# A decoder step on one core: the first two weight units behind three norms multiply the unrooted stream

**Profile.** How to read it: one execution, slowest core, us unless ns; L and a number is a source line. 1 busy time by engine, 2 the same in 40 slices (tenths; PEclk the granted TensorE clock), 3 DMA queues, 4 the chain that set the end, 5 groups by cost and what they waited for, 6 DMA issues and landing times.

```text
span 3126.6 us, 49177 instructions
## 1 busy us (share of the span) xinstructions
PE 2976.7 (95%) x19358; PEld 2782.6 (89%) x19358; DVE 1389.6 (44%) x2015; ACT 870.7 (28%) x1464; POOL 1134.3 (36%) x567
## 2 busy tenths in 40 slices
PE   6999999899999999998999899989899999999996
PEld 4877789899999999997999766648899999999996
DVE  6455761643443444345103365642543434344345
ACT  3233440431221212123212255541340312122122
POOL 1322246333333333332333355534333333333331
PEclk8999999999999999999999899999999999999998
DMA  6776122111111111111534555583111111111111
GB/s 223 249 249 239 52 101 74 47 41 47 40 47 40 47 40 47 41 41 66 164 136 171 145 124 118 163 347 115 47 40 48 40 47 40 47 40 47 40 47 70
DMA packets 100218, 294.62 MB, mean 94 GB/s; under 512 B 15008, under 2 KB 16416, under 8 KB 99856
## 3 DMA queue, kind: packets, MB, share of 16 engines
q1 hardware_dynamic: 86368, 243.53, 23.6%
q10 hardware_dynamic: 13744, 49.61, 4.6%
HBM read 253.00 MB, written 40.10 MB: 94 GB/s over the span
## 4 chain that ended last, share of the span: by engine, by line
PE 45%; issue 28%; POOL 9%; DVE 2%; ACT 1%; DMA 1%; SPq 0%; POOLq 0%; ACTq 0%; DVEq 0%
PE PS L689 36%; POOL WH L625 5%; POOL WL L628 4%; PE PS L1002 2%; PE PS L985 2%; PE PS L969 1%; PE PS L970 1%; PE PS L707 1%; ACT PX L1430 1%; DMA KB<-in_cache_k 0%; PE PS L1016 0%; PE PS L1048 0%; DVE X L2059 0%; DMA Q<-logs 0%; PE PS L971 0%
## 5 line engine op out<-in xcount | busy, mean ns | idle before, releaser
L625 POOL TENSOR_TENSOR WH<-WRAW,ZERO 128x1024 fp32r<-128x1024 f32 x212 | 416.7, 1966 | 1751.8 <-ACTq L1135 1240.7
L689 PE MATMUL PS<-HH,WH 128*128 128x342 f32 (+1 forms) x3120 | 691.8, 330 | 11.4 <-ACT RI L1226 3.8
L689 PE MATMUL PS<-HH,WL 128*128 128x342 f32 (+1 forms) x3120 | 690.3, 329 | 0.0
L689 PE MATMUL PS<-HL,WH 128*128 128x342 f32 (+1 forms) x3120 | 690.0, 330 | 0.0
L689 PEld LDWEIGHTS PS<-HH,WH 128*128 128x128 f32 x3120 | 553.8, 189 | 20.6 <-issue 17.2
L628 POOL TENSOR_TENSOR WL<-WRAW,WH 128x1024 fp32r<-128x1024 f32 x212 | 550.4, 2596 | 16.6
L689 PEld LDWEIGHTS PS<-HL,WH 128*128 128x128 f32 x3120 | 555.3, 190 | 0.0
L689 PEld LDWEIGHTS PS<-HH,WL 128*128 128x128 f32 x3120 | 552.1, 189 | 0.0
L1828 DVE SCALAR_TENSOR_TENSOR FC<-FU,FCW,FC 128x1024 f32<-128x1024 f32 x96 | 240.2, 2502 | 569.8 <-ACT FC L1282 569.8
L689 PE MATMUL PS<-AH,WH 128*128 128x342 f32 (+1 forms) x1152 | 255.0, 329 | 6.9 <-DVE AL L1846 5.0
L1277 ACT ACTIVATE FU<-PS 128x1026 f32<-128x1026 f32 x96 | 98.8, 1029 | 562.9 <-PE PS L689 561.6
(11 more groups left out here) (264 smaller groups left out, 3518.3 us busy)
## 6 DMA issues: line engine op xcount, KB each, us to landing
WRAW<-in_wstream SPq DMA_DIRECT2D x212, 512.0 KB, 3.5
MS<-in_mod_w SPq DMA_DIRECT2D x96, 512.0 KB, 7.0
KB<-in_cache_k SPq DMA_DIRECT2D x32, 512.0 KB, 8.9
VB<-in_cache_v SPq DMA_DIRECT2D x32, 512.0 KB, 7.7
K<-k_split SPq DMA_DIRECT2D x48, 256.0 KB
Q<-q_split SPq DMA_DIRECT2D x48, 256.0 KB
out_kv<-STG ACTq DMA_DIRECT2D x16, 545.0 KB, 3.1
MU<-in_mod_w SPq DMA_DIRECT2D x16, 512.0 KB, 13.3
```

The lines of the kernel that those rows point to most:

```text
L625: pool.tensor_tensor(WH[:, u, :], WRAW[:, u, :], ZERO[:].broadcast_to([P, UNIT]), ALU.add).then_inc(hi.sem, 1)
L689: mm = pe.matmul(PS[:, o:o + hi - lo], lhs(n), rhs[:, k, lo:hi], start=first and n == 0 and m == 0, stop=last and n == len(kts) - 1 and m ...
```

**Starting point.**

| what | value |
|---|---|
| median of three runs | 3135.05 us (3131.7 to 3136.63) |
| the profiled execution's own time | 3128.05 us |
| its span in the profile | 3126.6 us |
| mean granted TensorE clock | 0.977 |
| TensorE matmul, busy | 2976.7 us (95%) |
| VectorE, busy | 1389.6 us (44%) |
| ScalarE, busy | 870.7 us (28%) |
| GpSimd, busy | 1134.3 us (36%) |

**Reference program.**

```python
def _modnorm(x, g, shift, scale):
    n = x * rsqrt(mean(x * x, axis=-1) + EPS) * g
    return n * (1.0 + scale)[:, None, :] + shift[:, None, :]

# per layer
hn = _modnorm(x, norm_mix_g, sh1, sc1);  x = x + (1 + g1) * mixer(hn)
hn = _modnorm(x, norm_ffn_g, sh2, sc2);  x = x + (1 + g2) * conv_ffn(hn)   # starts with hn @ w_up
# between the layers
hk = _modnorm(x, kv_norm_g, kv_shift, kv_scale);  proj = hk @ kv_w         # keys, values, forget logits
# at the end
y = _rmsnorm(x, final_norm_g)
```

**Change tried.** Behind norms 1, 2 and 4 the first two units no longer wait for the root. ScalarE rounds X times the scale to a raw high part and VectorE makes its low part, both placed where the earlier operands are no longer read. TensorE multiplies the two units by these (`raw_units`), with the square sums and the spreading of the root between the raw products, in PSUM columns from 3072 on. VectorE then multiplies the prompt's columns in PSUM by the root; the samples' columns and two columns that hold the shift are multiplied with the finished operand into the same bank, and ScalarE adds the resulting shift as a bias. The rooted operand HH, HL is still made for the third and later units, by `raw_norm`. Behind norm 2 the two first units are now keys, and the forget logits come after four units instead of two. At the start the conditioning is loaded first and alone on SyncE's queue, ten constants go to ScalarE's queue, and the table for lambda is computed after the first strip of the modulation.

```diff
+        def raw_units(n):
+            ...
+            for k in range(KT):
+                pe.wait_ge(raw_hi.sem, raw_hi.next())
+                high(0, k)
+                if k == 3:
+                    square_sums()
+            pe.wait_ge(free[1].sem, free[1].next())
+            for k in range(KT // 2):
+                high(1, k)
+                if k % 2:
+                    spread_two(k // 2)
+            for k in range(KT):
+                pe.wait_ge(raw_lo.sem, raw_lo.next())
+                mm = low(0, k)
+            mm.then_inc(S["raw_main"], 1)
+            for k in range(KT // 2):
+                low(1, k).then_inc(S["raw_used"], 1)
+            for k in range(KT // 2, KT):
+                if k == KT // 2 + 1:
+                    pe.wait_ge(samples_in.sem, samples_in.next())
+                    pe.wait_ge(S["raw_scaled"], 2 * RAW_ORDER.index(n) + 1)
+                    samples_and_shift(0)
+                high(1, k)
+                mm = low(1, k)
+                if k < KT - 1:
+                    mm.then_inc(S["raw_used"], 1)
+            mm.then_inc(S["raw_main"], 1)
+            samples_and_shift(1)
...
-            two_units()
-            up(GC - 1)
+            raw_units(n)
+            up(GC - 1, hn)
...
-        norm()
-        two_units()
+        raw_units(2)
+        unit_job(0, HH, HL, hn)
+        unit_job(1, HH, HL)
...
+        def raw_high(n, k, tile):
+            act.activation(HN[:, tile, 0:SEQ], X[:, k, 0:SEQ], ACT.Copy, scale=MOD[:, NORMS[n][1] + k, 0:1])\
+               .then_inc(S["raw_hi"], 1)
+        def shifted(u):
+            act.wait_ge(raw_shift.sem, raw_shift.next())
+            act.sem_inc(S["used_act"], 1)
+            act.wait_ge(raw_scaled.sem, raw_scaled.next())
+            o = SLOT[u] + 1024 + TC - 2 * PC
+            chain(act.activation(SHC[:], PS[:, o:o + 2], ACT.Copy))
+            act.activation(two_banks(u), two_banks(u), ACT.Identity, bias=SHC[:, 0:1])
+            act.activation(third_prompt(u), third_prompt(u), ACT.Identity, bias=SHC[:, 0:1]).then_inc(ready[u].sem, 1)
+        def raw_norm(n, beside):
+            ...
+            for k in range(KT):
+                act.wait_ge(S["raw_used"], (KT - 1) * RAW_ORDER.index(n) + min(raw_needed(n, k), KT - 1))
+                if raw_needed(n, k) == KT:
+                    act.wait_ge(S["raw_main"], 2 * RAW_ORDER.index(n) + 2)
+                act.wait_ge(tn.sem, tn.next())
+                act.activation(HH[:, k, 0:SEQ], (TQ if n == 2 else TN)[:, k % 2, 0:SEQ], ACT.Identity,
+                               bias=MOD[:, sh + k, 0:1]).then_inc(S["act_hi"], 1)
+                if k in beside:
+                    beside[k]()
...
+            raw_norm(n, {0: lambda: shifted(0), 1: lambda: first_up(0), 2: lambda: tap_out(0, 0),
+                         4: lambda: shifted(1), 5: lambda: first_up(1), 6: lambda: tap_out(0, 1)})
...
+        def raw_low(n, k, high, low):
+            dve.wait_ge(raw_hi.sem, raw_hi.next())
+            STT(HN[:, low, 0:SEQ], X[:, k, 0:SEQ], MOD[:, NORMS[n][1] + k, 0:1], HN[:, high, 0:SEQ].bitcast(F32),
+                ALU.mult, ALU.subtract).then_inc(S["raw_lo"], 1)
+        def rooted(n, u):
+            dve.wait_ge(S["raw_shift" if u else "raw_main"], 2 * RAW_ORDER.index(n) + u + 1)
+            TT(two_banks(u), two_banks(u), two(RS[:, 0:2 * PC]), ALU.mult)
+            TT(third_prompt(u), third_prompt(u), RS[:, 2 * PC:SEQ], ALU.mult).then_inc(S["raw_scaled"], 1)
+        def raw_norm(n, beside):
+            ...
+            lows(range(KT - 2, KT) if n == 2 else range(3))
+            variance(raw=True)
+            if n != 2:
+                lows((3,))
+            newton()
+            if n != 2:
+                lows(range(4, KT))
+            ...
+            rooted(n, 0)
+            scaled(n, 0)
+            scaled(n, 1)
+            for k in range(KT):
+                lowered(n, k)
+                if k in beside:
+                    beside[k]()
+                if k + 2 < KT:
+                    dve.wait_ge(los.sem, los.now())
+                    scaled(n, k + 2)
...
-        for dst, src in ((CT, "cT"), (MODB, "mod_b"), (NGAIN, "gains"), (ID, "ident"), (CQ, "mask"),
-                         (RGP, "rg_par"), (H0, "rg_h0"), (KVB, "kv_b"), (EA, "pick_head"), (BM, "req_rows"), (MQ, "pick_q")):
-            sp.dma_start(dst[:], I[src]).then_inc(S["consts"], 16)
+        sp.dma_start(CT[:], I["cT"]).then_inc(S["c_in"], 16)
...
         mod_rows(0)
         rms()
         mod_tiles(0)
+        lambda_tables()
         mod_rows(1)
```

More of the change, by code:

```diff
@@ L140, in chunk_ended, with raw_needed @@
     return 2 + a if b > a else None
+RAW_HI = {1: (0, 1, 2, 3, 4, 10, 11, 12), 2: tuple(range(KT)), 4: tuple(range(KT, 2 * KT))}
+RAW_LO = {1: (8, 9, 5, 6, 7, 13, 14, 15), 2: tuple(range(KT, 2 * KT)), 4: tuple(range(KT))}
+RAW_ORDER = (1, 2, 4)
+ROOT_ORDER = (3, 0, 1, 2)
+def raw_needed(n, k):
+    return max(r for r in range(KT) for t in (RAW_HI[n][r], RAW_LO[n][r]) if t in (k, KT + k)) + 1
 QUARTER = 273
@@ L157 @@
 LOGQ = TC // 4
+RAW_PIECES = ((0, PC), (PC, 2 * PC), (2 * PC, SEQ))
 class Count:
@@ L216, in trunk @@
     HL = at("HL", O_HN + KT * TB, [P, KT, T], F32R)
+    HN = at("HN", O_HN, [P, 2 * KT, T], F32R)
     w = Area(O_W, O_C)
@@ L240, in trunk @@
     TINY = c("TINY", [P, 1])
+    SHC = c("SHC", [P, 2])
     NM = c("NM", [P, 4])
@@ L397, in trunk @@
     names = """w_raw0 w_raw1 pool_hi split_done used_pe used_act used_dve ready0 ready1 free0 free1
-        mu0 mu1 mu2 mu3 mu4 mu5 mu6 mu7 ms0 ms1 ms2 ms3 ms4 ms5 mods_used consts filled sigmoid silu mods_row mods_turned mods_tile mods_done lam_exp sp_done x_in
+        mu0 mu1 mu2 mu3 mu4 mu5 mu6 mu7 ms0 ms1 ms2 ms3 ms4 ms5 mods_used c_in consts filled sigmoid silu mods_row mods_turned mods_tile mods_done lam_exp sp_done x_in
         act_sq dve_acc dve_var rs_root rs_rows rs_psum act_root hi_part act_his act_hi dve_tn dve_tns dve_lo act_self dve_self
+        raw_hi raw_lo raw_main raw_scaled raw_shift raw_used raw_smp sums_done
         rg_halo gate_w0 gate_w1 conv_free xc_ready act_tanh act_sqrt pair_free late_done hn_free
@@ L446, in third_bank, with third_prompt @@
         return PS[:, SLOT[slot] + 1024:SLOT[slot] + 1024 + TC - 2 * PC]
+    def third_prompt(slot):
+        return PS[:, SLOT[slot] + 1024:SLOT[slot] + 1024 + SEQ - 2 * PC]
     block = ctx.enter_context(nc.Block())
@@ L676, in _ @@
         act_chunk = Count(S["act_ready"], 1)
+        raw_hi, raw_lo, kept = Count(S["raw_hi"]), Count(S["raw_lo"]), Count(S["act_root"])
+        samples_in = Count(S["raw_smp"])
         def tiles(t, u):
@@ L745, in two_units, with part, high, low @@
                         mm.then_inc(ready[u], 1)
+        def raw_units(n):
+            def part(u, k, w_, x, tiles_of, first, last):
+                for c, (lo, hi) in enumerate(RAW_PIECES):
+                    o = SLOT[u] + 512 * c
+                    mm = pe.matmul(PS[:, o:o + hi - lo], w_[:, u, k * P:(k + 1) * P], HN[:, tiles_of[n][k], lo:hi],
+                                   start=first, stop=last)
+                return mm
+            def high(u, k):
+                part(u, k, WH, HN, RAW_HI, k == 0, False)
+                part(u, k, WL, HN, RAW_HI, False, False)
+            def low(u, k):
+                return part(u, k, WH, HN, RAW_LO, False, k == KT - 1)
+            def samples_and_shift(u):
+                o = SLOT[u] + 1024 + SEQ - 2 * PC
+                for k in range(KT):
+                    for w_, x in ((WH, HH), (WL, HH), (WH, HL)):
+                        mm = pe.matmul(PS[:, o:o + T - SEQ], w_[:, u, k * P:(k + 1) * P], x[:, k, SEQ:T], start=False,
+                                       stop=k == KT - 1 and x is HL, skip_group_check=True)
+                mm.then_inc(S["raw_shift"], 1)
+            def square_sums():
+                pe.wait_ge(acc.sem, acc.next(KT - 2))
+                acc.next(2)
+                for j in range(4):
+                    pe.matmul(PS[32 * j:32 * j + 32, 3072:3072 + QUARTER], ONES[:, 0:32],
+                              ACC[:, quarter(j):quarter(j) + QUARTER], start=True, stop=True, skip_group_check=True)
+                for u in range(2):
+                    pe.wait_ge(sq.sem, sq.next(1 if u else KT - 1))
+                    for j in range(4):
+                        mm = pe.matmul(PS[32 * j:32 * j + 32, 3072:3072 + QUARTER], ONES[:, 0:32],
+                                       SQ[:, u, quarter(j):quarter(j) + QUARTER], start=False, stop=True,
+                                       skip_group_check=True)
+                mm.then_inc(S["sums_done"], 1)
+            def spread_two(half):
+                if half:
+                    pe.wait_ge(kept.sem, kept.next(2))
+                    kept.next(2)
+                else:
+                    pe.wait_ge(rows_done.sem, rows_done.next())
+                for i in range(2):
+                    j, o = ROOT_ORDER[2 * half + i], 3072 + 512 * i
```

(241 more changed lines are left out.)

**After the run.** The kernel now needs 0.59% more time.

The kernel became slower: 3151.11 us, median of four runs (3147.94 to 3154.04), against 3133.38 us before. The ratio is 1.0059, 95% interval 1.0047 to 1.0072.

The account below looks back on a forecast made before the run. The prediction took TensorE to bound the kernel; 14.7 us at three norms and 3 us at the start made 17 to 18 us off 3135, so 3118 us, range 3107 to 3130.

Parts of the forecast that it names:

- The start: Start of the kernel, up to the first modulation product: 3 us won.
- The two terms: At the start: x issued 4.7 us earlier; lambda table, about 7 us of VectorE, gives back about 2.
- TensorE goes straight on with the unrooted stream: At the three norms: TensorE continues with raw products without waiting for the root; third unit could start some 9 us earlier.
- The third unit's end: Behind the second norm: near 598.3 us against 602.9 before, 4.6 us won a norm, about 5.5 behind the down projection.
- its operations, all counted at 1.28 us: VectorE behind a norm: rooted operand, 8 tiles with two operations each, about 21 us; eight raw low parts, 10 us.
- TensorE's own work: Ahead of the third unit: raw products, sums, spread and 48 narrow matmuls take about 29 us.
- The gain behind the norms: Three norms on the path: 4.6 us a norm, about 5.5 behind the down projection, together 14.7 us.
- The rival at 3153 us: VectorE and ScalarE wait in turn, third unit ends some 7 us later at three norms; about 3153 us; slower 0.06.

**Why the prediction was wrong.**

The forecast was 3118 us, the kernel took 3151.11. The main cause: the new code waits for the split weights of both units ahead of the first raw product. The second unit's weights share a buffer with those of the last product ahead of the norm, so GpSimd splits them only when TensorE has already stopped. TensorE stood still for 4.6, 6.9 and 4.5 us at the three norms and then ran 4 to 6 us of products slowly, at a granted clock of 0.70, 0.50 and 0.52 in the 5 us behind the restart. With that wait moved to where the second unit's products begin, and nothing else changed, the kernel took 3134.22 us instead of 3151.11 (the kernel before, measured beside it: 3130.38).

Point by point:

- **The start, forecast 3 us, right in its sum.** The first rooted product came 2.85 us earlier. The two terms were both too large and made up for each other, so the sum is right by luck: x was issued 4.7 us earlier but the first product of the modulation came 3.2 us earlier (17.72 for 20.94), and the lambda table held the second strip's copy by 0.5 us where about 2 were forecast. By norm 1 the gain was 3.0 us in the profile of the change, 1.6 in that of the kernel with the wait moved.
- **"TensorE goes straight on with the unrooted stream": this is the step that failed.** The forecast followed data and engines and left out the weights' buffers. The same wait stood in the kernel before, where it cost nothing: the sums and the root took longer than the split. Taking the root off the path made the split the next thing on it.
- **The third unit's end, forecast 45.6 us behind the last product, was 56.3; before it was 50.5.** With the wait moved it is 50.0: about 6.3 of the 10.7 us missed are the wait and the low clock behind it. The other 4.4 are terms that were sized too small, read from the traces and not tried alone. VectorE sets this end, for TensorE waits 4.2 us for a low tile inside the unit: its operations, all counted at 1.28 us, take up to 3.37 us when GpSimd splits weights beside them. At norm 1 with the wait moved, three raw low parts took 5.83 us together, where four without a split beside them took 4.87, and three operations on rooted tiles took 3.28, 1.72 and 3.37 us: some 6.7 us more than without a split. That is more than the 4.4 us, so other terms of VectorE's time must have been sized too large; which, the forecast doesn't show. TensorE's own work was sized too small as well, 31.2 us up to the third unit where 29 were forecast: the 48 narrow products for samples and shift take 5.2 us a norm, 0.11 us each, where about 3 were left for them beside the other products as these measured. That delays the third unit's start, and its end at most by way of ScalarE, which waits for the narrow products.
- **The gain behind the norms, forecast 14.7 us at three norms, did not come even with the stop taken away.** With the wait moved, the fifth unit behind norm 1 starts 63.3 us behind the last product, against 62.4 before; at norm 4 it is 63.3 against 62.3, and from norm 2 to the queries 257.0 against 255.1: 3.8 us lost. TensorE's idle time ahead of the first units became a wait of 3.5 to 4.2 us inside the later ones, and about 5 us of narrow products. The third unit's weight buffer is also set free later, 58.9 us behind the last product instead of 52.0: ScalarE gets to that unit only behind the first chunk, whose convolution VectorE begins when its rooted tiles are done, 48.6 us behind the last product instead of 37.8. The fifth unit then waits 1.35 us for its weights; the forecast ended at the third unit and took the rest to run through.
- **The rival at 3153 us named a near time and the wrong reason.** It had VectorE and ScalarE wait for each other. They do, by 2.1 us at norm 1 (VectorE for one high tile), but with the wait moved, letting ScalarE make the second tile first gained 2.3 us in all, within the noise and not at the norms. That 3153 lies so near 3151.11 is luck. Cutting VectorE's raw low parts to a sixteenth of their columns, with the early wait in place, changed nothing: 3151.06 us.

VectorE's slow operations stand in the timeline of the kernel after, within the making of the rooted tiles:

```profile
590.38 2.72 POOL L644 TENSOR_TENSOR WH<-WRAW,ZERO 128x1024 fp32r<-128x1024 f32 x1 [5.16 <-ACTq L1306]
...
591.25 0.87 DVE L1834 TENSOR_TENSOR PS<-PS,RS 128x684 f32<-128x684 f32 x1
...
593.17 3.20 POOL L647 TENSOR_TENSOR WL<-WRAW,WH 128x1024 fp32r<-128x1024 f32 x1
...
594.10 3.36 DVE L1801 SCALAR_TENSOR_TENSOR HL<-TN,MOD,HH 128x1024 fp32r<-128x1024 f32 x1
...
597.50 1.28 DVE L1785 SCALAR_TENSOR_TENSOR TN<-X,MOD,RS 128x1024 f32<-128x1024 f32 x1
```

The operation with two operands in SBUF that starts at 594.10 takes 3.36 us; it ends at 597.46, 1.09 us behind the end of the split beside it (596.37). The next, of the same size and with no split beside it, takes 1.28. The product that reads one operand from PSUM (591.25) runs beside a split and takes 0.87 us; the same product at 574.64, with no split beside it, took 0.88. The Trainium skill, "SBUF — State Buffer", section "Who interferes with whom", states that a VectorE instruction with two SBUF inputs contends with a GpSimd instruction that reads SBUF, and one with at most one SBUF input, outside the two-port performance modes, doesn't. The trace agrees with both: 3.36 against 1.28 us, and 0.87 against 0.88 us.

**What to carry to other kernels.**

Before work is moved forward into an idle stretch, list every wait at its head, buffers and weights included, and look when each ends; a wait that was hidden behind the one taken away becomes the new start. Ask for each operand at its first use and not at the head of the block. And count what the work behind the stretch needs from the engines that are loaded instead: here, with the wait moved, the time taken from ahead of the first units came back as waits inside the third and fourth and ahead of the fifth.

**What the runs showed of the hardware.**

- A stop cost more than its length. After idle 4.6 us at norm 1 the granted clock from 555 to 560 us was 0.70, and five steps of three products took 3.96 us instead of 2.35: 1.6 us on top. At norm 2, after 6.9 us, the clock from 1446 to 1451 us was 0.50 and it was 2.7 us on top (seven steps in 6.03 us instead of 3.3). A wait of 2.5 us in the last down projection of layer 0 was followed by a granted clock of 0.50 in the kernel before and of 1.00 in the kernel after.
- Products of 66 columns, each with weights of its own, started 0.111 us apart (from 577.75 to 580.20, 22 steps in 2.45 us), against about 0.158 us for 342 columns, three to a set of weights: a fifth of the columns for 70% of the time.
- Of two releases 0.01 us apart (1446.34 and 1446.35) the profile named the one that had not ended the wait: with the early wait for the split moved, the 6.9 us were gone.
- VectorE's operation of 128 x 1024 with two operands in SBUF took 3.36 us beside GpSimd's split and 1.28 us alone, and the split beside it took 3.20 us instead of 2.35.
